# Attention values and row sums in one full-array matmul, with ones between the heads of v

### What does this kernel compute?

```python
x = layer_norm(DN_ALPHA * x + 0.5 * swiglu(x, w_gate1, w_up1, w_down1))      # d_ff 4096
q, k, v, lx, lg, fg = split(x @ w_in)                                         # 8 heads of 64
cum = cumsum(log_sigmoid(fg), axis=1)
s = q @ k.T / 8 + cum[t] - cum[s]          # for s <= t, -1e30 elsewhere
p = softmax(s)                             # exp(s) over its row sum
fox = p @ v                                # 64 values a head
lru = gelu(lg) * rg_lru(conv(lx))
x = layer_norm(DN_ALPHA * x + concat(fox, lru) @ w_out)
x = layer_norm(DN_ALPHA * x + 0.5 * swiglu(x, w_gate2, w_up2, w_down2))
```

### What does the change do?

In v each pair of heads takes 132 columns: 64 of the even head, two of ones, 64 of the odd head, two unused. One matmul for each head of the pair reads a window of 128 of these columns. The window of the even head gives its values on partitions 0 to 63 and its row sum on partition 64 of bank 6; that of the odd head gives its row sum on partition 63 and its values on 64 to 127 of bank 7. Half of the 128 output rows of each is not used. VectorE copies the partitions with the sums to a buffer, and GpSimd issues two transfers that spread each sum row over 64 partitions. ScalarE copies the values in two halves. The reciprocals stand 5 ticks behind the pair's end instead of 1, in tile 0 still 1. GpSimd writes the ones, once for each tile.

```diff
-VW = NCH * 512 + 64
+VB = 528
+VW = NCH * VB
...
     def vblk(j):
-        return Vf[:, j * 512:(j + 1) * 512]
+        return Vf[:, j * VB:(j + 1) * VB].rearrange("p (h n) -> p h n", h=8)[:, :, 0:64]
+
+    def vwin(j, c, e):
+        return Vf[:, j * VB + 132 * c + 2 * e:j * VB + 132 * c + 2 * e + 128]
...
+    RECIP = [5 if UT[i][NJ[i]] - UT[i][0] > 8 else 1 for i in range(NT)]
...
             elif j == 0:
-                pe.wait_ge(s_ova, 4 * i + c)
-                pe.wait_ge(s_ovd, 4 * i + c)
+                pe.wait_ge(s_ova, 2 * (4 * i + c))
+                pe.wait_ge(s_ovd, 2 * (4 * i + c))
...
             for e in range(2):
-                pe.matmul(bank(6)[64 * e:64 * e + 64, c0:T], lhsT=vblk(j)[:, (2 * c + e) * 64:(2 * c + e + 1) * 64],
-                          rhs=Pt[:, w % 2, e, c0:T], start=j == 0, stop=j == NJ[i] - 1)
-            for e in range(2):
-                ins = pe.matmul(bank(7)[64 * e:64 * e + 64, c0:T], lhsT=Vf[:, VW - 64:VW],
-                                rhs=Pt[:, w % 2, e, c0:T], start=j == 0, stop=j == NJ[i] - 1)
+                ins = pe.matmul(bank(6 + e)[:, c0:T], lhsT=vwin(j, c, e), rhs=Pt[:, w % 2, e, c0:T],
+                                start=j == 0, stop=j == NJ[i] - 1)
...
-            act.copy(out=Ov[:], in_=bank(6)).then_inc(s_ova, 1)
+            for e in range(2):
+                p = slice(64 * e, 64 * e + 64)
+                act.copy(out=Ov[p, :], in_=bank(6 + e)[p, :]).then_inc(s_ova, 1)
...
-            dve.tensor_copy(out=rs[:], in_=bank(7)).then_inc(s_ovd, 1)
+            dve.tensor_copy(out=sums[64:96, :], in_=bank(6)[64:96, :]).then_inc(s_ovd, 1)
+            dve.tensor_copy(out=sums[32:64, :], in_=bank(7)[32:64, :]).then_inc(s_ovd, 1)
 
         def inverse(i, c, hf):
-            dve.wait_ge(s_ovd, 4 * i + c + 1)
+            dve.wait_ge(s_rs, 32 * (4 * i + c + 1))
...
-                    elif o == 1 or o == 2:
-                        inverse(i, c, o - 1)
-                    elif o == 3:
+                    elif o == RECIP[i] or o == RECIP[i] + 1:
+                        inverse(i, c, o - RECIP[i])
+                    elif o == RECIP[i] + 2:
                         finish(i, c)
...
+        def spread_sums(i, c):
+            g = 4 * i + c
+            pool.wait_ge(s_ovd, 2 * g + 2)
+            pool.wait_ge(s_fox, g)
+            pool.dma_start(out=rs[0:64, :], in_=sums[64:65, :].unsqueeze(1).to_broadcast([1, 64, T])).then_inc(s_rs, 16)
+            pool.dma_start(out=rs[64:128, :], in_=sums[63:64, :].unsqueeze(1).to_broadcast([1, 64, T])).then_inc(s_rs, 16)
+
+        def v_ones(i):
+            pool.wait_ge(s_ve, 4 * i + 4)
+            pool.memset(Vf[:, 4 * i * VB:(4 * i + 4) * VB].rearrange("p (c n) -> p c n", c=16)[:, :, 64:66], 1.0).then_inc(s_one, 1)
...
+                for c in range(4):
+                    if t == pair_end(i, c):
+                        spread_sums(i, c)
```

More of the change, by code:

```diff
@@ L87, in build_program @@
     ones = sb("ones", [128, 128])
+    sums = sb("sums", [128, T])
     e127 = sb("e127", [128, 128])
@@ L121, in stg_ap @@
             return kT[:, :, 3072:4096].bitcast(F32)
-        return Vf[:, (8 + 8 * s_) * 512:(16 + 8 * s_) * 512].bitcast(F32).rearrange("p (a n) -> p a n", a=4)
+        return Vf[:, VW - 4096 * (3 - s_):VW - 4096 * (2 - s_)].bitcast(F32).rearrange("p (a n) -> p a n", a=4)
     def mixT(mc):
@@ L180, in build_program @@
     s_ovd = sem("s_ovd")
+    s_one = sem("s_one")
+    s_rs = sem("s_rs")
     s_ri = sem("s_ri")
@@ L462, in pv @@
                 wait_wfree(pe, i, 7)
-                pe.wait_ge(s_const, 1)
+                pe.wait_ge(s_one, i + 1)
             elif j == 0:
-                pe.wait_ge(s_ova, 4 * i + c)
-                pe.wait_ge(s_ovd, 4 * i + c)
+                pe.wait_ge(s_ova, 2 * (4 * i + c))
+                pe.wait_ge(s_ovd, 2 * (4 * i + c))
             pe.wait_ge(s_p, 2 * w + 2)
@@ L625, in out_proj @@
                             elif dh == 0 and tc == 2:
-                                pe.wait_ge(s_ova, 4 * i + 4)
-                                pe.wait_ge(s_ovd, 4 * i + 4)
+                                pe.wait_ge(s_ova, 2 * (4 * i + 4))
+                                pe.wait_ge(s_ovd, 2 * (4 * i + 4))
                             elif dh == 1:
@@ L828, in projection @@
                     act.wait_ge(s_pj, 22 * pt + idx + 1)
-                    act.copy(out=vblk(4 * pt + idx), in_=bank(b)).then_inc(s_ve, 1)
+                    act.copy(out=vblk(4 * pt + idx), in_=bank(b).rearrange("p (h n) -> p h n", h=8)).then_inc(s_ve, 1)
                 elif kind == "fg":
@@ L912, in finish @@
             dve.wait_ge(s_ri, 2 * (4 * i + c) + 2)
-            dve.wait_ge(s_ova, 4 * i + c + 1)
+            dve.wait_ge(s_ova, 2 * (4 * i + c + 1))
             dve.tensor_tensor(out=foxT[:, c, :], in0=Ov[:], in1=rs[:], op=ALU.mult).then_inc(s_fox, 1)
@@ L1240, in gpsimd_program @@
         pool.memset(e127[:], 1.0)
-        pool.memset(Vf[:, VW - 64:VW], 1.0)
         pool.memset(expo[:, 0:1], -0.5)
@@ L1258, in gpsimd_program @@
             cast(BASE["in", 0] + 2 + e)
+        v_ones(0)
         for i in range(NT):
@@ L1274, in gpsimd_program @@
                     cast(m + 4 + e)
+                v_ones(i + 1)
                 if i < 6:
```

### Where does the old version spend its time?

One profiled execution on the slowest core, in us unless ns is written; L12 is line 12 of the kernel. 1 busy time (PEld: TensorE's weight loads), 2 busy tenths in 40 slices (PEclk: granted clock), 3 DMA queues, 4 the chain that ended last, 5 costly groups with the idle time before them and its releaser, 6 DMA issues.

```text
span 3963.5 us, 56271 instructions; the slowest of 8 cores (3945.4 to 3963.5 us)
## 1 busy us (share of the span) xinstructions
PE 3716.1 (94%) x18492; PEld 1536.1 (39%) x18492; DVE 1720.7 (43%) x2369; ACT 1483.8 (37%) x2244; POOL 370.7 (9%) x422
## 2 busy tenths in 40 slices
PE   6997889999889999999999999999999999989898
PEld 2433343344433344433443334433344333422243
DVE  2344645645454354534445254533445324522344
ACT  1124433332333322343224433255332554466410
POOL 1012211101110010000100010000100000100000
PEclk8998999999999999999999999999999999999999
DMA  8888679744895346643545334543345423321254
GB/s 232 271 293 280 216 230 296 216 159 148 284 294 179 120 146 234 187 159 123 150 149 175 107 117 154 160 149 97 118 154 159 141 87 103 128 80 60 85 152 135
DMA packets 187171, 666.68 MB, mean 168 GB/s; under 512 B 18832, under 2 KB 27024, under 8 KB 172432
## 3 DMA queue, kind: packets, MB, share of 16 engines
q1 hardware_dynamic: 178448, 654.70, 51.1%
q0 software_dynamic: 8448, 8.39, 1.6%
HBM read 596.96 MB, written 74.45 MB: 169 GB/s over the span
## 4 chain that ended last, share of the span: by engine, by line
PE 78%; DMA 6%; issue 6%; DVE 6%; ACT 3%; POOL 1%; DVEq 0%; SPq 0%; POOLq 0%; ACTq 0%
PE pbig L546 35%; PE pbig L564 18%; PE pbig L703 5%; PE pbig L472 5%; PE pbig L454 4%; DMA kT<-w_tiles 4%; PE pbig L475 3%; PE pbig L583 3%; PE pbig L598 1%; PE pbig L670 1%; DMA xTs<-xT 1%; ACT lxu L740 1%; DVE xres L886 1%; DVE xres L1024 1%; DVE xres L1060 1%
## 5 line engine op out<-in xcount | busy, mean ns | idle before, releaser
L546 PE MATMUL pbig<-xTs,ws 128*128 128x512 bf16 x7680 | 1746.1, 381 | 44.8 <-DVE hT L1013 33.3
L546 PEld LDWEIGHTS pbig<-xTs,ws 128*128 128x128 bf16 x7680 | 720.5, 98 | 1024.1 <-issue 220.3
L740 ACT ACTIVATE lxu<-pbig,biasT 128x512 bf16<-128x512 f32 (+3 forms) x1152 | 687.7, 648 | 601.6 <-PE pbig L454 596.1
L564 PE MATMUL pbig<-ws,hT 128*128 128x512 bf16 x3840 | 880.6, 382 | 4.5 <-DVE hT L1013 2.4
L1008 DVE SCALAR_TENSOR_TENSOR sg<-sg,pbig 128x512 f32<-128x512 f32 x480 | 329.5, 686 | 866.4 <-ACT sg L798 866.2
L798 ACT ACTIVATE sg<-pbig 128x512 f32<-128x512 f32 x480 | 284.3, 597 | 849.8 <-PE pbig L546 849.5
L564 PEld LDWEIGHTS pbig<-ws,hT 128*128 128x128 bf16 x3840 | 359.8, 98 | 494.4 <-issue 96.8
L1013 DVE TENSOR_TENSOR hT<-sg,pbig 128x512 bf16<-128x512 f32 x480 | 329.8, 687 | 316.5 <-PE pbig L546 299.5
L1024 DVE SCALAR_TENSOR_TENSOR xres<-pbig,xres 128x512 f32<-128x512 f32 x240 | 161.3, 681 | 452.2 <-PE pbig L564 451.1
L454 PE MATMUL pbig<-qT,kT 64*128 64x512 bf16 (+3 forms) x1152 | 216.0, 369 | 26.2 <-ACT lxu L740 24.7
L472 PE MATMUL pbig<-lxu,Vf 128*64 128x512 bf16 (+3 forms) x1152 | 225.7, 388 | 12.1 <-ACT Ov L746 7.1
(11 more groups left out here) (110 smaller groups left out, 1977.3 us busy)
## 6 DMA issues: line engine op xcount, KB each, us to landing
ws<-wscr SPq DMA_DIRECT2D x686, 512.0 KB, 3.5
Vf<-w_tiles SPq DMA_DIRECT2D x113, 1024.0 KB, 9.4
kT<-w_tiles SPq DMA_DIRECT2D x57, 1024.0 KB, 10.4
wscr<-ws SPq DMA_DIRECT2D x110, 512.0 KB, 6.4
xres<-x SPq DMA_DIRECT2D x8, 2048.0 KB, 11.9
out<-xres SPq DMA_DIRECT2D x32, 512.0 KB, 7.6
lnp<-ln_g SPq DMA_DIRECT2D x24, 512.0 KB, 6.3
lnp<-ln_b SPq DMA_DIRECT2D x24, 512.0 KB, 7.5
```

The lines of the kernel that those rows point to most:

```text
L546: ins = pe.matmul(bank(b), lhsT=ws[:, sl, dc * 256 + (fc % 2) * 128:dc * 256 + (fc % 2 + 1) * 128], rhs=xT[:, par, dc, :], start=dc == 0, ...
L564: ins = pe.matmul(bank(tc), lhsT=hT[:, fc, tc * 128:(tc + 1) * 128], rhs=ws[:, sl, fcl * 512:(fcl + 1) * 512], start=fc == 0, stop=fc == 15)
L740: act.activation(out=Pt[:, w % 2, e, c0:T], in_=bank(4 + e)[:, c0:T], func=AF.Exp, scale=0.125, bias=biasT[:, j, 2 * c + e:2 * c + e + 1]) ...
```

### How fast was the old version?

| | |
|---|---|
| time, median of 3 runs | 3976.29 us (3972.76 to 3979.03) |
| the profiled execution | 3965.38 us |
| span of its slowest core | 3963.5 us |
| TensorE busy with matmuls | 3716.1 us, 94% |
| VectorE busy | 1720.7 us, 43% |
| ScalarE busy | 1483.8 us, 37% |
| GpSimd busy | 370.7 us, 9% |
| granted TensorE clock, mean | 0.978 |
| DMA issue of a 512 KB weight slot, median us to landing | 3.5 us |

### Faster or slower?

Run time went up by 2.7%.

The changed kernel takes 4091.87 us as the median of four runs, against 3977.66 us for the kernel before beside it. The ratio is 1.0274, 95% interval 1.0202 to 1.0346: slower by 2.7%, about 109 us. The profiled execution's span is 4069.3 us, against 3963.5 us.

What follows compares the result with a forecast made beforehand. The prediction took TensorE, busy 94% of the span, to bound the kernel where the change acts; its terms summed as -72 + 7 + 17 + 10 = -38 us, so 3938 us, range 3910 to 3964 us.

Steps and rivals of the forecast that it cites:

- The gain of the products: In each attention unit on TensorE, two full matmuls save 0.13 us; 576 units make about 72 us, all on the path.
- The double copies and the later reciprocals: At pair ends, doubled ScalarE and VectorE copies cost 7 us; later reciprocals in late tiles, delaying the transposes, 17 us.
- The wait for the transfers: In tile 0, VectorE sits through each transfer, an estimated 4 us to landing; four pairs give about 10 us.
- The slower side: VectorE waits for the transfer at nearly every pair end, holding up FFN products: 96 us against 72, 4000 us; chance 0.06.

### Why was the prediction wrong?

The forecast was faster, 3938 us (3910 to 3964 us). Measured was 2.7% slower. The main cause is a wait at the end of each pair of heads. There the row sums are spread by two transfers that land 6.1 and 8.1 us (medians) after their issue. The reciprocals wait for them in VectorE's ordered list, and with them wait the FFN's products and the output projection. VectorE stood 197.3 us in all, TensorE ran dry, and behind such gaps it worked for a while at 1.2 GHz instead of 2.4 GHz (a mean clock of 0.62 in the 7 us behind one of 4.77 us). With the transfers and the wait left out and everything else of the change kept, the kernel took 3944.04 us, ratio 0.9923 instead of 1.0274: about 140 us hang on them.

- **The gain of the products** was put at 72 us (0.13 us for a unit, that is one block of 128 keys for one pair of heads; 576 units, which is rather 75 us; all on the path). The saving in a clean unit is as forecast: the products take 0.44 us instead of 0.56 us. With the products alone changed, and the old copies and reciprocals kept without transfers, the kernel gained 1.33%, 53 us. The mechanism was right, the size a third too large, as "all on the path" doesn't hold where the units stand close. The last tile gave 2.9 us of 15: with four FFN matmuls between two units, a unit starts every 1.88 us with the old and with the new products. That the four half-array matmuls cost about the time of two and a half full ones (0.56 over 0.216 us), and not four, was read rightly; the two of a pair start almost together. The Trainium skill, "TensorE: Matmul & The Clock Gate", section "Wait — 56ns, not 53.3ns?", puts matmuls of 512 columns at full clock 215.7 ns apart, and the trace agrees with 0.216 us (32 in 7.07 us).

- **The double copies and the later reciprocals** were put at 7 + 17 = 24 us. The kernel with the products alone took 0.9867 of the time of before, and with the double copies and the later reciprocals added, still without transfers, 0.9923. The difference is 0.0056, 22 us, with an uncertainty of about 10 us from the two intervals. The size held, the place only in part: the forecast let the 17 us end in TensorE's wait for the transposes, which grew only from 60.5 to 64.6 us, while the output projection, which waits for the later result of the last pair, grew from 136 to 151 us in sum.

- **The wait for the transfers** is the step that failed. It was put at 4 us of landing, taken from the 3.5 us of the large weight transfers, and charged to the four pairs of tile 0 only, 10 us (four times 4 us would have been 16 us). There were three faults in it. The landing was 6.1 and 8.1 us, although each transfer moves only 128 KB, and with the copies and the issue before it nearly 11 us lie between a pair's end and the landing. Next, the reciprocals stood five steps of the FFN loop (ticks of four matmuls) behind the pair's end in tiles 1 to 7, and that was taken as enough cover. But a tick is no fixed time: before the change, attention of tile 1 went through 182 ticks in 179 us, so five ticks are 4.9 us there, while tile 7 went through its 120 in 257 us, 10.7 us for five. VectorE waited 39.4 us in tile 0, 20 to 30 us in each of tiles 1 to 6 and 5.1 us in tile 7, there for the last pair alone. And the last pair of each tile needed more cover than any other, as its result is what the output projection waits for. With the reciprocals 14 ticks behind, except in tile 0 and at the last pairs, no wait was left where they had moved, and the ratio fell to 1.0123; with the last pair of each tile freed of transfer and wait instead, it fell to 1.0126. Each is worth about 60 us.

- **The clock** was no term of the sum. The mean fell from 0.978 to 0.963 and came back to 0.973 to 0.976 without transfers. What it cost can be read beside the idle time. Between the profiled executions of the changed kernel and of the one without transfers the span differs by 126 us (4069.3 and 3943.1 us). TensorE's idle time differs by 93 us (373.7 and 281.0 us), and its busy time by 33 us (3695.6 and 3662.1 us) for the same 17340 matmuls. With the transfers the clock was at the lower level within 20 us of the first reciprocal at 20 of 32 pair ends, without them at 4. So, by an estimate from these numbers, a quarter of the loss was paid in slower matmuls behind the gaps and three quarters in the gaps.

- **The slower side** was named as VectorE standing at nearly every pair's end, 32 times 3 us for 4000 us, and given 6%. That is what happened, with 29 of 32 ends and more than double the wait: 6.8 us at each (197.3 over 29). The rival was right in kind and much too cheap, and its chance too small. Its price hung on a landing time, and the profile before had no row of a transfer from one partition of the on-chip memory to 64. It did have one of GpSimd's transfers, which took four times the 3.5 us that was used, and which should at least have widened the range (out<-in, engine, KB each, median us to landing):

```profile
xTs<-xT POOLq DMA_DIRECT2D x16, 512.0 KB, 15.0
```

The Trainium skill, "DMA: Bandwidth & Descriptors", section "Anatomy of one DMA — SWDGE (gpsimd) path", has a fit of 2.0 us plus the bytes over 436e3 for one transfer issued by GpSimd. An estimate from that page for 128 KB is 2.3 us. The trace differs: 6.1 and 8.1 us; the measurement decides, and the estimate would have misled still more than the 4 us did.

### What carries over to other kernels?

A transfer put between two steps of an engine that works in order costs the part of its landing time that other work listed before the wait doesn't cover. Count that cover in microseconds of the fastest stretch and not in loop steps, and look at the last round separately, where what follows waits for the result. Take the landing time of a small transfer from a row of its own kind (source, spread, issuing engine), not from the median of the large streams. An idle gap of a few microseconds on TensorE can be paid twice, in the gap and in the matmuls that run at the lower clock behind it (93 and 33 us here). A saving in one engine's work counts only where that engine sets the pace: the products' 0.12 us a unit came nearly in full in tiles 1 to 4 and hardly at all in tile 7. No kernel measured here that still divides every value by its own row sum is faster than the one before; the nearest, with the reciprocals 14 ticks behind, takes 1.0123 of its time.

### What was not expected of the hardware?

- Two transfers of 128 KB, each spreading one partition's 2 KB over 64 partitions, landed 6.1 and 8.1 us after their issue in the median (up to 11.1 us), when 512 KB weight slots landed in 3.8 us in the same kernel. In the trace a pair's two transfers are 64 packets of 4 KB; the first starts 1.1 us after the first issue, a packet takes 1.0 us in the mean and up to 2.9 us, and the last is through 8.2 us after that issue. Whether the single source partition or the queue sets this wasn't tried.
- Four matmuls on half the columns, in pairs, took 0.56 us until the next full one, two full ones 0.44 us: the two of a pair overlap, and 0.12 us is all there was to win in a unit.
- A 4.77 us gap on TensorE was followed by a 7 us stretch at a mean clock of 0.62.
